# Order of VectorE's work in the DeltaNet groups of a two-layer streaming trunk: sums of a finished group ahead of the inverse's steps, last taps two steps sooner, L turned two steps later

## The chip, the cores and the metric

The kernel runs on one core of a Trainium2 chip. The metric is the device time of one execution in microseconds. Before the change it is 2770.26 us, the median of three runs (2769.66 to 2771.37).

## The reference, cut to what matters

The program is the forward pass of two layers over 256 tokens of width 2048, in float32. Layer 0 has forgetting attention and a convolution module side by side; layer 1 is a gated DeltaNet. Each layer ends with a SwiGLU block. Only the DeltaNet mixer matters for the change:

```python
proj = h @ w_in                                  # q, k, v, z and two gates
qkv = silu(causal_depthwise_conv(qkv, short_conv))        # 4 taps
q, k = l2_normalize(q) * 128 ** -0.5, l2_normalize(k)
lower = where(strict, einsum("nbhid,nbhjd->nbhij", kb, kc) * decay, 0)   # per chunk of 64
sol = triangular_solve(lower + eye, concat([vb, kb * exp(gcum)]))
# scan over the chunks: intra = (q k^T) * decay; o from state and intra
o = rms_norm(o, o_norm) * silu(z)
return o @ w_out
```

There are 32 value heads, which share 16 query and key heads in pairs.

## The kernel before

**Groups and chunks.** Every weight matrix is walked in *groups* of 512 output columns. A group accumulates in four PSUM banks acc[m], m = 0 to 3, of 128 columns each. Its contraction is cut into four *chunks* c = 0 to 3 of up to four tiles of 128 rows. Each weight chunk is loaded by DMA into `raw`. ScalarE rounds it to `w_hi` (L586) and VectorE subtracts to get the rest, `w_lo` (L1030), both in two halves, one chunk ahead of TensorE. TensorE multiplies w_hi with both parts of the activations (L1922, 16 matmuls of 512 columns in a chunk) and w_lo with the high part (L1915, 16 of 256 columns). In the last chunk it does so for m = 0, 1 first and then for m = 2, 3, so that acc[0] and acc[1] are done early.

**Sums.** When acc[m] is done, ScalarE copies its second half to `tmp[m % 2]` (L593) and VectorE adds the first half into `ut` or `gt` (L1036). This frees the bank: the next group's first matmul into acc[m] waits for it (`acc_free`), and ScalarE's copy for m waits for the sum of m-2. After the next group's first split VectorE multiplies the result by rstd (L1100).

**The DeltaNet stage.** The projections of the DeltaNet are made head set by head set (four sets of eight value heads). While the groups of one set of weights are multiplied, the delta rule of the set before is worked out between them. A round has six groups: z0, z1, q, k, v0, v1 (segment `in1`, three rounds); in the fourth round (`in1_last`) four groups of the output projection stand in place of q to v1. So "set 1" is the first such round. Each engine has a generator for the delta rule (`gdn_pe`, `gdn_act`, `gdn_dve`, `gdn_pool`) that is advanced by `tick` at fixed places of the main program: six times per chunk, 24 per group, 144 per round. `upto(clock, n)` means: what follows is issued at step n of the round. The steps of all engines are numbered alike, and the order of each engine's instructions is fixed when the program is built; semaphores alone set the time. A round's groups start at steps 0, 24, 48, 72, 96 and 120, their last chunks at 18, 42, 66 and so on.

**What the steps hold.** TensorE makes the norms (L2068), the products k k^T (L2076), from step 20 the scores k q^T (L2159, pair a of heads at step 20 + 2a), from step 27 the turned L (L2086), and from step 73 the turned v (L2094), the levels of the inverse (L2104, L2116, L2169), the products with the right-hand sides (L2126, L2132, L2138 with pairs at steps 118 and 120) and the outputs. VectorE masks L (L1548, pair a at step 15 + 2a) and the scores I (L1556, step 25 + 3a), inverts the 32-wide diagonal blocks in 33 steps from step 36 (L1634 to L1711; step 36 + n is its step n, and after n = 16 every second one is empty), subtracts from the right-hand sides vb (L1600, step 115 + a) and scales the outputs (L1606) and zs (L1613, step 135 + a). Before the inversion GpSimd writes L's diagonal blocks to memory and reads them back as `Lb` (L1748, L1752), once all four pairs of L are masked. ScalarE takes exponentials of the decays (L961, L971) and copies the turned L back (L1014).

**The last chunk of a group** on VectorE, in the order before: first half of the next split, a step, sum 0, a step, second half of the split, sum 1, three steps, sums 2 and 3, a step. ScalarE has its copies in the same pattern (`in_turn`).

**Short convolution.** The q, k and v groups get four taps with two half steps each (L1125, L1127), q = 0 to 7, in the next group's chunks 0 to 2: half step q at place h of chunk c with q = 4c + h - 2. They read `ut` and write `gt`. ScalarE's silu (L795) follows in the last chunk of that next group.

Of the kernel before, what the change touches and what calls it, by code (L numbers as in the profile page):

```python
# [151 lines left out]
def trunk(nc, x, norm_mix0, w_in0, fgate_bias0, conv_w0, conv_b0, conv_ln_g0, conv_ln_b0, w_out0,  # L152
# [14 lines left out]
    with ctx:  # L167
# [590 lines left out]
        def in_turn(steps, on, sum_, split):  # L758

            for n, m in enumerate((0, None, 1, None, 2, 3)):  # L760
# [6 lines left out]
                if on and n == 1:  # L767
                    split(1)

        def act_apart(act):  # L770

            act.sem_inc(act_mark, 1)
# [164 lines left out]
        def gdn_act(act, j):  # L937
            clock = [0]
            ends = isinstance(j, int) and j == SETS - 1
            if isinstance(j, int) and j == 0:  # L940
                act.wait_ge(gg_act, 5)
                act.wait_ge(gg_dve, 4)
                squares(act, 0)
            for n in range(4):
                yield from upto(clock, 4 + n)
                act.wait_ge(l2_pe, j + 1)
                q = n < 2
                nc.scalar.activation(qk_sq[:, n // 2, 2 * (n % 2):2 * (n % 2) + 2, :].rearrange("p a t -> p (a t)"),
                                     aux[n][:], ACT.Ln, bias=eps[:, 1:2] if q else eps[:, 0:1],
                                     scale=float(P) if q else 1.0).then_inc(l2_act, 1)  # L950
            for n, h in enumerate((1, 0)):
                yield from upto(clock, 8 + n)
                act.wait_ge(l2_act, 7 * j + 5)
                nc.scalar.activation(qk_sq[:, h], qk_sq[:, h], ACT.Exp, scale=-0.5).then_inc(l2_act, 1)

            for h in range(SV):
                yield from upto(clock, 10 + h)
                if h == 0:
                    act.wait_ge(gd_pool, NO * j + O_LMASK)
                row = bass.ds(SV * j + h, 1)  # L960
                nc.scalar.activation(L[:, h, 0], L[:, h, 0], ACT.Exp, scale=-1.0, bias=gate_cb[:, 0, row])  # L961
                last = nc.scalar.activation(L[:, h, 1:3], L[:, h, 1:3], ACT.Exp, scale=-1.0, bias=gate_cb[:, 1, row])  # L962
                if h % 2:
                    last.then_inc(gd_act[h // 2], 1)
            for h in range(SV):
                yield from upto(clock, 19 + (3 * h) // 2)
                if h == 0:
                    act.wait_ge(gd_pool, NO * j + O_IMASK)
                row = bass.ds(SV * j + h, 1)
                for n in range(3):  # L970
                    last = nc.scalar.activation(I[:, h, n], I[:, h, n], ACT.Exp, bias=gate_n[:, n, row])  # L971
                if h % 2:
                    last.then_inc(gd_act[h // 2], 1)
                if h % 2 == 0 and h >= 6:
                    lt_copy(act, j, h // 2 - 3)
            for a in range(1, SQ):
                yield from upto(clock, 30 + 3 * a)
                lt_copy(act, j, a)
            for a in range(SQ):
                yield from upto(clock, 95 + a - 2)  # L980
                y_copy(act, j, a, P_Y5, 96)
            for a in range(SQ):
                yield from upto(clock, 103 + a)
                y_copy(act, j, a, P_Y6, 64)
            for t, tk, need in ((0, 111, P_U0), (1, 119, P_V1)):
                for a in range(SQ):
                    yield from upto(clock, tk + a)
                    act.wait_ge(gd_pe[a], NP * j + need)
                    nc.scalar.activation(vb[:, 2 * a:2 * a + 2, t], aux[a][:, 0:2 * P].rearrange("p (b c) -> p b c", b=2),
                                         ACT.Copy).then_inc(gd_act[a], 1)  # L990
            for a in range(SQ):
                yield from upto(clock, 123 + a)
                act.wait_ge(gd_pe[a], NP * j + P_O)
                for q in range(4):
                    last = nc.scalar.activation(os_[:, a, q], aux[a][:, q * P:(q + 1) * P], ACT.Square,
                                                accum_out=o_ss[:, a, q:q + 1])
                last.then_inc(gd_act[a], 1)
            yield from upto(clock, 128)
            all_heads(act, gd_act, NA * (j + 1))
            nc.scalar.activation(o_rs[:], o_ss[:], ACT.Ln, bias=eps[:, 0:1], scale=1.0 / P).then_inc(rms_o, 1)  # L1000
            act.wait_ge(rms_o, 2 * j + 1)
            nc.scalar.activation(o_rs[:], o_rs[:], ACT.Exp, scale=-0.5).then_inc(rms_o, 1)
            yield from upto(clock, 136)
            if not ends:
                squares(act, j + 1)
            yield from upto(clock, 144)
# [16 lines left out]
        def vector_program(dve):  # L1023
# [17 lines left out]
            def room(here, before):  # L1041

                s, i, b, kind = here.s, here.i, here.b, here.g.kind
                if kind == "resid":
                    if not (isinstance(here.i, int) and resid_no(here) == 0):
                        dve.wait_ge(resid_added, 4 * resid_no(here))
                    if s.pair:
                        dve.wait_ge(h_ready, s.pair)
                    if s.name == "in1_last":
                        dve.wait_ge(conv_silu, s.silu + 2)  # L1050
                elif kind == "gate":
                    if not (isinstance(i, int) and i + s.pair == 0):
                        dve.wait_ge(h_prod, s.pair + i)
                elif kind == "up":
                    if not (isinstance(i, int) and i + s.pair == 0):
                        dve.wait_ge(h_ready, s.pair + i)
                    dve.wait_ge(resid_added, 4 * s.resid)
                elif kind == "glu_val" and i:
                    dve.wait_ge(glu_made, i)
                elif kind.startswith("gdn"):  # L1060
                    dve.wait_ge(resid_added, 4 * s.resid)
                    if before is not None and before.g.kind.startswith("gdn"):
                        dve.wait_ge(conv_silu, before.silu + 1)

            def place(here):
# [45 lines left out]
            def conv_step_of(here, q):  # L1111

                s = q // 2
                n0 = 4 * here.conv
                i, b = here.i, here.b - here.s.conv_of[0]
                j = i + 1 if here.s.name == "in1" else 0
                ct = (4 * j, 16 + 4 * j, 32 + 8 * j, 36 + 8 * j)[b]
                if s:
                    dve.wait_ge(sc_step, 2 * n0 + q - 1)
                else:  # L1120
                    dve.wait_ge(scaled, here.scaled + 1)
                for m in range(2 * (q % 2), 2 * (q % 2) + 2):
                    w = short_w[:, 3 - s, bass.ds(ct + m, 1)]
                    if s == 0:
                        last = nc.vector.tensor_scalar(gt[:, m], ut[:, m], w, None, ALU.mult)  # L1125
                    else:
                        last = nc.vector.scalar_tensor_tensor(gt[:, m, s:T], ut[:, m, 0:T - s], w, gt[:, m, s:T],  # L1127
                                                              ALU.mult, ALU.add)
                last.then_inc(sc_step, 1)
# [32 lines left out]
            def visit(here, before, kc):  # L1162
# [17 lines left out]
                for c in range(NCH):  # L1180
# [38 lines left out]
                        tick(steps, WOVEN(s, i, c, 1))  # L1219
                    if c < NCH - 1:  # L1220
                        for h in range(4):
                            q = 4 * c + h - 2
                            tick(steps, 1 if on else 0)
                            if taps and 0 <= q < 8:
                                conv_step_of(before, q)
                    else:
                        if g.kind == "fox2":
                            long_conv(s, i, b, c)
                        elif s.name in ("glu", "qkv"):
                            room(here, before)  # L1230
                            dst = place(here)
                            for m in range(GM):
                                sums(here, m, dst[:, m])
                                if m == 1:
                                    long_conv(s, i, b, c)
                        else:
                            room(here, before)
                            dst = place(here)
                            in_turn(steps, on, lambda m: sums(here, m, dst[:, m]), split)
                        if s.name == "qkv":  # L1240
                            conv_adds_dve(dve, *ADDS(12 * i + 4 * b + c))
                            tick(steps, WOVEN(s, i, c))
# [814 lines left out]
        def gdn_pe(pe, mm, tr, j):  # L2057
# [22 lines left out]
                pe.wait_ge(l2_dve, 2 * j + 2)  # L2080
                scores(pe, mm, j, a)
            for a in range(SQ):
                yield from upto(clock, 27 + 3 * a)
                pe.wait_ge(gd_dve[a], ND * j + D_I)
                for b in range(2):
                    last = tr(aux[a][:, fr(b)], L[:, 2 * a + b, 1], ident[:])  # L2086
# [202 lines left out]
```

## Time and profile before

| | |
|---|---|
| median of three runs | 2770.26 us |
| profiled execution, its own time | 2771.19 us |
| span of its trace | 2769.4 us |
| TensorE busy | 2709.0 us (98%) |
| VectorE busy | 1878.8 us (68%) |
| ScalarE busy | 1408.3 us (51%) |
| GpSimd busy | 526.2 us (19%) |
| mean granted clock of TensorE | 0.994 |

The time is within 2 us of the span, so a microsecond of the trace is one of the metric. A matmul record is as long as its way through the array; the next one starts before it ends. "Idle" in a row is the time from the end of the record before to the start of this one. The DeltaNet stage runs from about 1216 to 1928 us; its four rounds start at about 1216, 1393, 1569 and 1746 us.

### The profile page before, as it was taken

To read this page: it belongs to the slowest core of one execution; us is meant where nothing else is said; L and a number is where in the kernel's file an instruction comes from. 1 tells how busy PE (TensorE), PEld (TensorE's weight loads), DVE (VectorE), ACT (ScalarE), POOL (GpSimd) and SP (SyncE) were. 2 spreads that over 40 slices of the span, in tenths; PEclk is the share of its full clock that TensorE was granted. 3 is DMA by queue.
4 is the path that set the end of the run, shared out by engine and by line. 5 is a ranking of instruction groups with operands and counts; after the bars stand their busy time and mean duration, and the time that the engine had idled before them with its cause. 6 is when DMAs were issued, how large, how long until landed. Compare 5 with 4: busy or idle time off the path is not lost. (4 is left out here: it accounts for less than half of the span.)

```text
span 2769.4 us, 42717 instructions
## 1 busy us (share of the span) xinstructions
PE 2709.0 (98%) x15949; PEld 2367.9 (85%) x15949; DVE 1878.8 (68%) x2417; ACT 1408.3 (51%) x2142; POOL 526.2 (19%) x477
## 2 busy tenths in 40 slices
PE   8999999999999999999999999999999999999998
PEld 6887888888888888887878878878888888888887
DVE  5899675555555557878689787885765555555545
ACT  5577544444444444565573654745444444444444
POOL 0001342121211125211020110221521212101215
PEclk9999999999999999999999999999999999999999
DMA  6554455565555555555455554653556655555543
GB/s 204 193 187 150 140 183 187 192 189 190 186 194 183 193 179 187 185 208 178 153 192 171 183 171 148 222 183 131 195 189 187 193 186 191 188 186 194 183 172 132
DMA packets 246300, 502.14 MB, mean 181 GB/s; under 512 B 10976, under 2 KB 11593, under 8 KB 244873
## 3 DMA queue, kind: packets, MB, share of 16 engines
q1 hardware_dynamic: 237504, 473.99, 52.1%
q0 software_dynamic: 5840, 25.80, 2.8%
q8 instruction: 94, 1.54, 0.2%
q10 hardware_dynamic: 2808, 0.38, 0.1%
q14 instruction: 54, 0.43, 0.0%
HBM read 492.68 MB, written 7.45 MB: 181 GB/s over the span
## 5 line engine op out<-in xcount | busy, mean ns | idle before, releaser
L1030 DVE TENSOR_TENSOR w_lo<-raw,w_hi 128x1024 fp32r<-128x1024 f32 (+1 forms) x912 | 1147.2, 1293 | 667.7 <-ACT w_hi L586 666.0
L586 ACT ACTIVATE w_hi<-raw 128x1024 fp32r<-128x1024 f32 (+1 forms) x912 | 908.0, 1039 | 900.1 <-PE acc L1915 893.6
L1922 PE MATMUL acc<-xs,w_hi 128*128 128x512 f32 x5120 | 1273.6, 396 | 27.4 <-DVE ut L1036 12.5
L1922 PEld LDWEIGHTS acc<-xs,w_hi 128*128 128x128 f32 x5120 | 934.6, 189 | 217.9 <-issue 20.6
L1915 PEld LDWEIGHTS acc<-xs,w_lo 128*128 128x128 f32 x5120 | 665.2, 191 | 34.9 <-DVE w_lo L1030 5.6
L1915 PE MATMUL acc<-xs,w_lo 128*128 128x256 f32 x5120 | 684.2, 283 | 3.1 <-DVE w_lo L1030 3.1
L1922 PE MATMUL acc<-hs,w_hi 128*128 128x512 f32 x1920 | 469.0, 393 | 3.7 <-DVE hs L1479 1.9
L1922 PEld LDWEIGHTS acc<-hs,w_hi 128*128 128x128 f32 x1920 | 352.6, 190 | 71.0 <-issue 2.1
L593 ACT ACTIVATE tmp<-acc 128x256 f32<-128x256 f32 x448 | 169.1, 383 | 265.2 <-PE acc L1915 210.0
L1915 PEld LDWEIGHTS acc<-hs,w_lo 128*128 128x128 f32 x1920 | 251.4, 191 | 12.5
L1915 PE MATMUL acc<-hs,w_lo 128*128 128x256 f32 x1920 | 255.3, 283 | 0.0
L506 POOL TENSOR_TENSOR ut<-gt,ut 128x1024 f32<-128x1024 f32 x22 | 52.9, 2406 | 835.7 <-DVE ut L1100 835.7
L1036 DVE TENSOR_TENSOR ut<-acc,tmp 128x256 f32<-128x256 f32 x336 | 134.1, 421 | 101.5 <-ACT tmp L593 98.3
L484 POOL TENSOR_TENSOR xT<-xT,ut 128x256 f32 (+1 forms) x140 | 107.0, 787 | 489.3 <-DVE ut L1036 489.3
L1127 DVE SCALAR_TENSOR_TENSOR gt<-ut,short_w,gt 128x255 f32<-128x255 f32 (+2 forms) x192 | 80.6, 475 | 0.1
L493 POOL TENSOR_TENSOR sq_one<-xT 128x256 f32 (+1 forms) x60 | 70.8, 1180 | 8.0 <-POOL sq_acc L495 5.5
L495 POOL TENSOR_TENSOR sq_acc<-sq_acc,sq_one 128x256 f32<-128x256 f32 x60 | 69.9, 1166 | 4.7
L514 POOL TENSOR_TENSOR hs<-ut,hs 128x1024 f32 (+1 forms) x22 | 68.3, 3106 | 5.4 <-POOL hs L511 5.4
L1100 DVE TENSOR_TENSOR ut<-ut,rstd 128x1024 f32<-128x1024 f32 x48 | 61.2, 1274 | 0.0
L1036 DVE TENSOR_TENSOR gt<-acc,tmp 128x256 f32<-128x256 f32 x96 | 38.3, 421 | 30.6 <-ACT tmp L593 29.5
L610 ACT ACTIVATE gt<-gt 128x1024 f32<-128x1024 f32 x22 | 23.4, 1062 | 55.0 <-DVE gt L1100 55.0
L1425 ACT ACTIVATE prod<-u_pad,conv_w 128x256 f32<-128x256 f32 x120 | 49.9, 504 | 2.1 <-DVE conv L1437 1.2
(300 smaller groups left out, 1454.1 us busy)
## 6 DMA issues: line engine op xcount, KB each, us to landing
raw<-in_w_in SPq DMA_DIRECT2D x136, 1024.0 KB, 5.2
raw<-in_w_gate SPq DMA_DIRECT2D x88, 1024.0 KB, 5.2
raw<-in_w_up SPq DMA_DIRECT2D x88, 1024.0 KB, 5.2
raw<-in_w_down SPq DMA_DIRECT2D x64, 1024.0 KB, 5.0
raw<-in_w_out SPq DMA_DIRECT2D x48, 1024.0 KB, 5.1
raw<-in_w_down SPq DMA_DIRECT2D x32, 768.0 KB, 4.4
L<-g_rows POOLq DMA_DIRECT2D x4, 1536.0 KB, 9.2
I<-g_rows POOLq DMA_DIRECT2D x4, 1536.0 KB, 6.5
```

The source lines that it names most:

```text
L484: nc.gpsimd.tensor_tensor(row, row, ut[:, m], ALU.add).then_inc(resid_added, 1)
L493: nc.gpsimd.tensor_tensor(sq_one[:], row, row, ALU.mult).then_inc(sq_made, 1)
L495: nc.gpsimd.tensor_tensor(sq_acc[:], sq_acc[:], sq_one[:], ALU.add).then_inc(sq_added, 1)
L514: nc.gpsimd.tensor_tensor(hb[:, bass.ds(4 * i, 4), 1, :], ut[:], hi.bitcast(F32), ALU.subtract).then_inc(h_ready, 1)
L586: nc.scalar.activation(w_hi[:, c % 2, k], raw[:, c, k], ACT.Copy).then_inc(hi_ready, 2 if kc == 1 else 1)
L593: nc.scalar.activation(tmp[:, m % 2], acc[:, m, T:2 * T], ACT.Copy).then_inc(tmp_ready, 1)
L1030: nc.vector.tensor_tensor(w_lo[:, c % 2, k], raw[:, c, k], w_hi[:, c % 2, k].bitcast(F32), ALU.subtract).then_inc(lo_ready, 2 if kc == 1 e ...
L1036: nc.vector.tensor_tensor(dst, acc[:, m, 0:T], tmp[:, m % 2], ALU.add).then_inc(acc_free, 1)
L1100: nc.vector.tensor_tensor(dst, dst, rstd[:].unsqueeze(1).to_broadcast([P, 4, T]), ALU.mult)\
L1127: last = nc.vector.scalar_tensor_tensor(gt[:, m, s:T], ut[:, m, 0:T - s], w, gt[:, m, s:T], ALU.mult, ALU.add)
L1915: last = mm(acc[:, m, T:2 * T], w_lo[:, c % 2, k, cols], r[:, kk, 0], start=False, stop=end, skip_group_check=True)
L1922: mm(acc[:, m, :], w_hi[:, c % 2, k, cols], r[:, kk], start=kk == 0, stop=end, skip_group_check=True)
```

## The change

A new helper for VectorE puts sums 2 and 3 ahead of the steps that stood before them, and sum 0 ahead of the first step. ScalarE keeps `in_turn`. TensorE turns L two steps later and ScalarE copies it back at its steps 31, 34, 37 and 40 (before: 28, 33, 36, 39). The taps of v0 in the group v1 (the last of a round) start two steps sooner. In front of a group's sums the wait for the silu of the group before is kept only after a z group; the first taps of a group wait instead for the silu of the group before the one they work on.

```diff
+        def sums_in_turn(steps, on, sum_, split):
+            sum_(0)
+            tick(steps, int(on))
+            if on:
+                split(1)
+            tick(steps, int(on))
+            sum_(1)
+            tick(steps, int(on))
+            sum_(2)
+            sum_(3)
+            tick(steps, 3 * int(on))
...
-                if h % 2 == 0 and h >= 6:
-                    lt_copy(act, j, h // 2 - 3)
-            for a in range(1, SQ):
-                yield from upto(clock, 30 + 3 * a)
+            for a in range(SQ):
+                yield from upto(clock, 31 + 3 * a)
                 lt_copy(act, j, a)
...
-                    if before is not None and before.g.kind.startswith("gdn"):
+                    if before is not None and before.g.kind.startswith("gdn_z"):
                         dve.wait_ge(conv_silu, before.silu + 1)
...
                     dve.wait_ge(scaled, here.scaled + 1)
+                    if not (isinstance(here.i, int) and here.silu == 0):
+                        dve.wait_ge(conv_silu, here.silu)
...
-                            q = 4 * c + h - 2
+                            q = 4 * c + h - (0 if on and b == len(s.groups) - 1 else 2)
...
-                            in_turn(steps, on, lambda m: sums(here, m, dst[:, m]), split)
+                            sums_in_turn(steps, on, lambda m: sums(here, m, dst[:, m]), split)
...
-                yield from upto(clock, 27 + 3 * a)
+                yield from upto(clock, 29 + 3 * a)
                 pe.wait_ge(gd_dve[a], ND * j + D_I)
```

## Rows read from the trace of the kernel before

**Rows 1.** The page's busy times: busy us (share of the span) xinstructions.
```profile
PE 2709.0 (98%) x15949; PEld 2367.9 (85%) x15949; DVE 1878.8 (68%) x2417; ACT 1408.3 (51%) x2142; POOL 526.2 (19%) x477
```

**Rows 2.** TensorE's waits: engine, line, waited for: us, times, longest.
```profile
PE acc L1922 <- DVE ut L1036: 12.5, 17, 1.6
...
PE aux L2086 <- DVE I L1556: 3.8, 4, 1.0
```

**Rows 3.** Timeline of TensorE, set 1: start us, us, instruction, idle before.
```profile
1254.04 0.44 PE L2086 MATMUL aux<-ident,L 128*128 128x128 f32 x2 [0.93 <-DVE I L1556]
...
1273.73 2.32 PE L1922 MATMUL acc<-xs,w_hi 128*128 128x512 f32 x8
1277.64 2.11 PE L1922 MATMUL acc<-xs,w_hi 128*128 128x512 f32 x8 [1.59 <-DVE ut L1036]
...
1295.22 1.22 PE L1915 MATMUL acc<-xs,w_lo 128*128 128x256 f32 x8 [0.58 <-DVE w_lo L1030]
...
1300.29 1.17 PE L1922 MATMUL acc<-xs,w_hi 128*128 128x512 f32 x4 [1.06 <-DVE ut L1036]
1301.67 2.11 PE L1922 MATMUL acc<-xs,w_hi 128*128 128x512 f32 x8 [0.20 <-DVE ut L1036]
```

**Rows 4.** Windows, VectorE alone, set 1: stretch, length, busy (instructions), clock, DMA.
```profile
1271.90:1302.80 30.90, 30.50 (x42) 1.00 0.47 144
```

**Rows 5.** Timeline of VectorE, last chunk of z0, set 1.
```profile
1244.69 0.95 DVE L1548 TENSOR_TENSOR L<-aux,L 128x768 f32<-128x768 f32 x1
1247.51 1.23 DVE L1030 TENSOR_TENSOR w_lo<-raw,w_hi 128x1024 fp32r<-128x1024 f32 x1 [1.87 <-ACT w_hi L586]
...
1248.98 0.95 DVE L1548 TENSOR_TENSOR L<-aux,L 128x768 f32<-128x768 f32 x1
```

**Rows 6.** Timeline of TensorE, first chunks of z1, set 1.
```profile
1248.56 0.59 PE L2159 MATMUL aux<-qk_in 128*128 128x256 f32 x2
...
1256.22 1.09 PE L1922 MATMUL acc<-xs,w_hi 128*128 128x512 f32 x4
```

**Rows 7.** Timeline of VectorE around the inversion's first steps, sets 1 to 3.
```profile
1265.10 0.17 DVE L1634 TENSOR_TENSOR prod<-XTb,Lb 128x4 f32<-128x4 f32 x1 [3.43 <-DMA Lb<-l_diag]
...
1271.93 0.37 DVE L1634 TENSOR_TENSOR prod<-XTb,Lb 128x196 f32<-128x196 f32 x1 [0.67 <-ACT zs L795]
...
1446.33 1.23 DVE L1030 TENSOR_TENSOR w_lo<-raw,w_hi 128x1024 fp32r<-128x1024 f32 x1 [1.03 <-ACT w_hi L586]
1448.76 0.36 DVE L1634 TENSOR_TENSOR prod<-XTb,Lb 128x196 f32<-128x196 f32 x1 [1.20 <-ACT zs L795]
...
1623.17 1.22 DVE L1030 TENSOR_TENSOR w_lo<-raw,w_hi 128x1024 fp32r<-128x1024 f32 x1 [0.33 <-ACT w_hi L586]
```

**Rows 8.** Timeline of GpSimd: DMA issues of Lb, sets 1 and 2.
```profile
1260.09 1.07 POOL L1752 DMA_DIRECT2D Lb<-l_diag  x2 [4.40 <-DMA l_diag<-L]
...
1434.18 1.07 POOL L1752 DMA_DIRECT2D Lb<-l_diag  x2 [2.02 <-DMA l_diag<-L]
```

**Rows 9.** Timeline of VectorE, last chunk of v0, set 1.
```profile
1359.97 0.42 DVE L1036 TENSOR_TENSOR ut<-acc,tmp 128x256 f32<-128x256 f32 x1
1360.30 1.07 DVE L1600 TENSOR_TENSOR vb<-vb,aux 128x256 f32<-128x256 f32 x3
1362.46 0.90 DVE L1036 TENSOR_TENSOR ut<-acc,tmp 128x256 f32<-128x256 f32 x2 [1.09 <-ACT tmp L593]
```

**Rows 10.** Timeline of TensorE, last chunk of v0, set 1.
```profile
1360.48 1.05 PE L2138 MATMUL aux<-vb,XT 128*128 128x128 f32 x8
```

**Rows 11.** Timeline of TensorE, start of set 2.
```profile
1393.65 1.16 PE L1922 MATMUL acc<-xs,w_hi 128*128 128x512 f32 x4 [0.86 <-DVE ut L1036]
1395.03 1.20 PE L1922 MATMUL acc<-xs,w_hi 128*128 128x512 f32 x4 [0.21 <-DVE ut L1036]
```

**Rows 12.** Timeline of VectorE, group v1 of set 1.
```profile
1375.51 1.23 DVE L1030 TENSOR_TENSOR w_lo<-raw,w_hi 128x1024 fp32r<-128x1024 f32 x1 [6.32 <-ACT w_hi L586]
...
1392.43 0.74 DVE L1613 SCALAR_TENSOR_TENSOR zs<-aux,vec,zs 128x512 f32<-128x512 f32 x1
```

**Rows 13.** Timeline of GpSimd and of VectorE, start of set 2.
```profile
1397.47 3.24 POOL L1733 TENSOR_SCALAR_AFFINE_SELECT L<-L 128x1024 f32<-128x1024 f32 x2 [0.83 <-DMA L<-g_rows]
...
1399.68 2.11 DVE L1100 TENSOR_TENSOR ut<-ut,rstd 128x1024 f32<-128x1024 f32 x1
```

## The prediction

> **What bounds the kernel now.** I read the busy times first: TensorE is busy 98% of the span [rows 1], so only its gaps can be won. The list of waits then says what the gaps are. The change can touch two of its entries: 12.5 us on VectorE's sums (17 waits) and 3.8 us on VectorE's masked scores I (4 waits) [rows 2]. TensorE's timeline puts all of them in the DeltaNet stretch, where they repeat by set (176.8 us apart). The idle figure understates them, since a matmul's modelled end lies 0.39 us behind its start while the next one could start after 0.23; I count from start to start (16 large matmuls 3.65 us, four 0.91). In set 1 [rows 3]:
> - A, first turning of L at 1254.04: 1.1 us (0.93 idle + 0.16).
> - B, start of q after z1: m=2 starts 3.91 us after m=0 instead of 1.83: 2.1 us.
> - C, w_lo of q's last quarter: 0.58 + 0.16 = 0.7 us.
> - D, start of k after q: 1.06 + 0.16 = 1.2 us on m=0, and 1.38 instead of 0.91 us from m=0 to m=1: 1.7 us.
> - E, start of the next set's z0 after v1: 0.86 + 0.16 = 1.0, then again 0.5 for m=1: 1.5 us [rows 11].
>
> So about 7 us a set in three sets; in set 4 there are only A, a small D (0.4 and 0.2 idle) and a wait of 5.9 us for ScalarE's work on saved outputs, which follows VectorE's chain like D does.
>
> The last view is VectorE's own. Between 1271.90 and 1302.80 it is busy 30.50 of 30.90 us [rows 4]. B, C and D are therefore one thing: TensorE waits three times for one full queue, from inverse step i=7 of z1's last chunk to the sums of q.
>
> **B, C, D: sums ahead of steps.** The new order is S0, step, split, step, S1, step, S2, S3, three steps: the same instructions, in another order. At B, S2 no longer stands behind two further steps (0.6 and 1.1 us), so TensorE gets m=2 some 1.5 us sooner. But VectorE's sum of work up to D is unchanged. In q's last chunk the inverse has only two pieces (a reduction of 1.13 us and the final copies). Old: reduction, S0, split, S1. New: S0, reduction, split, S1. S0 comes 1.13 us sooner and S1 at the same time, and m=1 waits for S1. What B gives, C and the m=1 of D take back: the start of m=1 at 1301.67 [rows 3] stays tied to VectorE's chain. Net of this edit here: zero, plus whatever moves the start of the chain. Bounds: 2.1 us a set gained if nothing of B is handed on, none lost.
>
> **The start of that chain.** It begins at the later of two events: VectorE gets the diagonal blocks Lb back by DMA and works through i=1 to 6; or ScalarE has written zs and copied tmp. In set 1 the first wait ends at 1265.10 and the second at 1271.93 after 0.67 us of idle time. In set 2 the idle time is 1.03 before the split and 1.20 before the step; the 1.20 returns in sets 3 and 4, and the idle time before the split is 0.33 and 0.93 there [rows 7].
>
> The new order delays the blocks. In z0's last chunk the old order has L's third mask product at 1244.69, in the idle time before the split that waits for w_hi until 1247.51, and the fourth at 1248.98 [rows 5]. In the new order the third stands behind the split: 1247.51 + 1.14 = 1248.65, done at 1249.60. Then S1 (1249.52), S2, S3. S3 waits for ScalarE's copy, which waits for S1: about 1250.40. The fourth product starts at 1250.75 instead of 1248.98: 1.77 us later. GpSimd's DMAs of L wait for all four, so Lb lands 1.77 us later. TensorE's scores of pair 2 need the third product: they start at 1249.65 instead of 1248.56 [rows 6], 1.1 us lost, of which 0.3 comes back because m=2 waited there already. Against this the turning of L, two steps later, stands behind 16 small matmuls (1.9 us): I is ready at about 1254.3, TensorE is there at 1255.6, and A's 1.1 us are gone. Together TensorE reaches chunk 1 at 1255.8 instead of 1256.22 [rows 6]: 0.4 us gained. ScalarE copies L at its steps 31, 34, 37, 40, each behind the turning, in time it now spends idle (3.2 to 3.9 us before its w_hi); next reader is the turning of v at step 73. Cost zero; if a copy did hold up a w_hi, 0.4 us.
>
> Set 1: Lb +1.77, less 0.67 of idle = +1.1 us at D. Set 2: 1.77 against 2.23 of idle, so ScalarE decides: -0.4, +0.2 since S0 needs tmp, not only zs, = -0.2. Set 3: 1.77 - 1.53 = +0.2. Set 4: -0.2. Sum **+0.9 us**. Bounds: -1.6 (four times 0.4, no delay of Lb passed on) and +7.1 (four times 1.77). I take the middle course since each idle time is there to be read.
>
> **v0 to v1, the right-hand sides.** The last chunk of v0 carries VectorE's four subtractions from vb, which TensorE's next products need. Old: pair 0 before the split, pairs 1 to 3 from 1360.30, before S2, which waits until 1362.46 for tmp [rows 9]. New: pair 0 starts when the split is done, 1359.97; then S1; pair 1 at 1360.64, done 1361.06; S2, S3; pairs 2 and 3 behind S3, near 1363.5 and 1363.8. TensorE's products start at 1360.48 [rows 10]; that of pair 1 wants its input at 1360.88 and waits 0.2 us; pair 2 is wanted at 1363.45 and comes at 1363.9: 0.5 us. In all 0.7 us a set, four sets: **+2.8 us**. Bounds 0 and 1.1 a set (the whole of one w_lo split).
>
> **v1 to z0 (E): taps two steps sooner, silu wait gone.** Taps of v0 start two steps sooner, in a stretch where VectorE idles 6.32 us before 1375.51 [rows 12]; two of them leave the chunk in front of the boundary (2 x 0.8 us). They now also wait for the silu of k, issued a group earlier: nothing. The silu of v0 then starts near 1388.8 instead of 1390.09. VectorE: zs of pairs 0 to 2 from 1387.75, split to 1390.9, S0 to 1391.2, zs of pair 3 (before: ahead of S0, at 1392.43 [rows 12]), split to 1393.0, S1 done 1393.42. TensorE wants m=0 at 1392.6 and m=1 at 1393.54: both are there. The 1.5 us of E go in each of the three boundaries: **-4.5 us**. Bounds 0 and -4.5. What is late next is ScalarE's w_hi for the next chunk, with over 2 us to spare. Elsewhere the relaxed wait frees nothing: VectorE's silu waits are in z1, where the wait stays.
>
> Behind that boundary VectorE's product with rstd takes 2.11 us instead of 1.22 beside GpSimd's mask of L [rows 13]. Mask and DMA keep their time while VectorE comes 1.5 us sooner, so another instruction is slowed; about 1 us of slack before the next w_lo covers it. The Trainium skill (SBUF — State Buffer, "SBUF: two separate sides") calls the shared pair an exclusive lock that whichever starts first holds for a whole instruction. By that rule a block of up to one mask would come in one piece; the trace's 2.11 us are less than one of the two masks (1.6 us) and the product (1.22) together, so it agrees in direction only. If such blocks ate the 1.5 us at each boundary, the sum would be that of the third rival.
>
> **Sum.** +0.9 + 2.8 - 4.5 = -0.8 us. The profiled execution took 2771.19 us (span 2769.40), so it would take 2770.4; on the median of 2770.26 the forecast is **2769.5 us**.
>
> **Rivals.**
> 1. *VectorE's chain is not what holds D.* Then B, C and D go as well (4.5 us in three sets, 1.1 in set 4: 14.6), with A's 0.4 four times: 14.6 + 1.6 + 4.5 - 2.8 = 17.9, 2752.4 us. For it: 12.5 us of the waits name the sums. Against: 30.50 of 30.90 us busy. Chance 0.10.
> 2. *The added waits don't come.* If third product and right-hand sides are in time, A gives all its 1.1 us (four times) and the rest of those edits costs nothing: 4.4 + 4.5 = 8.9, 2761.4 us. It takes the second half of w_hi about a microsecond sooner; nothing moves it. Chance 0.15.
> 3. *E is handed on to the next set*, by the port shared with GpSimd or by L's masks: +3.7, 2774.0 us, still within 0.2%. Chance 0.10.
> 4. *Slower: Lb lands late in every set.* The blocks go out to memory and back among the weight loads; in set 1 that first leg made GpSimd wait 4.40 us, in set 2 2.02 [rows 8]. If a start 1.77 us later meets such a load in sets 2 to 4, Lb is 1.77 + 2.38 = 4.15 late there and the idle times cover 2.23, 1.53 and 2.14: 6.6 more. 6.6 + 1.1 + 2.8 - 4.5 = +6.0, 2776.3 us. It decides from a landing over about 2 us later. Against: sets 2 to 4 all show the short leg. Chance 0.15.
>
> **How the numbers follow.** The forecast has the remaining 0.50, with a range of its own of 2766 to 2773. A measurement of this kernel can tell 0.2%, 5.5 us, from no change. Faster by more: rivals 1 and 2, 0.25. Slower by more: rival 4 but for its lower part, 0.12. Same: 0.63. The range 2759 to 2776 leaves out rival 1 and the upper half of rival 4.
>
> **What would show it.** In the changed trace: no wait for ut at the start of z0; the wait for I at L2086 gone, one for L at L2159 (pair 2) of about 1 us in its place; m=2 of q no longer late, but longer waits for w_lo in q and for m=1 of k; new waits at L2138 for vb; VectorE without idle time from the end of z1 to the end of q. A shorter distance from one set's start to the next by 1 us in sets 2 and 3, and none in set 1. I am wrong if m=1 of k starts earlier against the chain's first step, if Lb's landing moves by other than 1.8 us, or if E remains.

## The result: half a per cent slower, and where the time went

The changed kernel takes 2782.73 us (median of six runs, 2779.49 to 2784.37) against 2770.52 us for the kernel before (six runs): a ratio of 1.0046, interval 1.0035 to 1.0056. The forecast was 2769.5 us with a range of 2759 to 2776. The profiled execution took 2782.68 us, 11.5 more than that of before, with a span of 2780.9 us and a granted clock of 0.992.

TensorE's waits of the changed kernel, in the columns of [rows 2] (L1928, L1935, L2151 and L2172 are L1915, L1922, L2138 and L2159 of before; VectorE's w_lo, sums, mask of L and first step are now at L1041, L1047, L1561 and L1647):

```profile
PE acc L1928 <- DVE w_lo L1041: 15.9, 13, 2.8
...
PE acc L1935 <- DVE ut L1047: 4.1, 4, 1.3
PE aux L2172 <- DVE L L1561: 4.1, 4, 1.0
...
PE aux L2151 <- DVE vb L1613: 1.3, 4, 0.3
```

The sums' 12.5 us are down to 4.1 and the wait for I is gone, but there are 15.9 us on w_lo where before there were 3.1. TensorE's timeline of set 1 has the two largest of them in z1's last chunk, just ahead of place B, and at place C. At B itself the 16 matmuls from 1277.44 now follow one another without a wait:

```profile
1250.05 0.67 PE L2172 MATMUL aux<-qk_in 128*128 128x256 f32 x2 [1.02 <-DVE L L1561]
...
1272.05 1.54 PE L1928 MATMUL acc<-xs,w_lo 128*128 128x256 f32 x8 [1.94 <-DVE w_lo L1041]
1273.39 3.27 PE L1935 MATMUL acc<-xs,w_hi 128*128 128x512 f32 x8
...
1277.44 3.82 PE L1935 MATMUL acc<-xs,w_hi 128*128 128x512 f32 x16
...
1298.55 1.22 PE L1928 MATMUL acc<-xs,w_lo 128*128 128x256 f32 x8 [1.92 <-DVE w_lo L1041]
...
1396.84 2.02 PE L1935 MATMUL acc<-xs,w_hi 128*128 128x512 f32 x8
```

The last row is the start of set 2: no wait there, where [rows 11] had 0.86 and 0.21 us.

VectorE's timeline, with the rows that answer to [rows 5] and [rows 7]:

```profile
1247.81 1.23 DVE L1041 TENSOR_TENSOR w_lo<-raw,w_hi 128x1024 fp32r<-128x1024 f32 x1 [2.75 <-ACT w_hi L586]
1248.95 0.95 DVE L1561 TENSOR_TENSOR L<-aux,L 128x768 f32<-128x768 f32 x1
...
1251.08 0.95 DVE L1561 TENSOR_TENSOR L<-aux,L 128x768 f32<-128x768 f32 x1
...
1269.08 0.17 DVE L1647 TENSOR_TENSOR prod<-XTb,Lb 128x4 f32<-128x4 f32 x1 [7.00 <-DMA Lb<-l_diag]
...
1269.36 1.22 DVE L1041 TENSOR_TENSOR w_lo<-raw,w_hi 128x1024 fp32r<-128x1024 f32 x1
...
1270.78 1.21 DVE L1041 TENSOR_TENSOR w_lo<-raw,w_hi 128x1024 fp32r<-128x1024 f32 x1
```

The fourth mask product starts at 1251.08 instead of 1248.98. Of these 2.10 us 0.32 lie ahead of the set's norms; the other 1.78 are the forecast's 1.77. But the first step, which needs Lb, then waits 7.00 us instead of 3.43. VectorE takes its instructions in order, so the w_lo splits behind that step wait too, and TensorE waits for them. From the first use of Lb to q's sum 1 it is 1265.10 to 1301.19 before, 36.1 us, and 1269.08 to 1304.52 after, 35.4: the chain is as long as it was and starts 4 us late.

GpSimd's timeline, set 1 and set 2 (rows as in [rows 8]; the idle time in front of Lb's issue is that of the way out, from the last l_diag DMA to its receipt):

```profile
1253.13 4.65 POOL L1761 DMA_DIRECT2D l_diag<-L  x8 [14.73 <-issue]
1261.97 1.07 POOL L1765 DMA_DIRECT2D Lb<-l_diag  x2 [4.20 <-DMA l_diag<-L]
...
1431.90 4.64 POOL L1761 DMA_DIRECT2D l_diag<-L  x8 [14.38 <-DVE L L1561]
1441.31 1.07 POOL L1765 DMA_DIRECT2D Lb<-l_diag  x2 [4.76 <-DMA l_diag<-L]
```

In set 2 the way out now costs 4.76 us instead of 2.02. The chain of work that ended last, followed through set 1 of the changed kernel (start, us, what), names the whole detour:

```profile
1251.08 0.96 DVE L L1561
...
1253.13 4.06 POOL l_diag L1761 x7
1257.19 4.20 DMA l_diag<-L
...
1261.97 0.53 POOL Lb L1765
1262.51 6.55 DMA Lb<-l_diag
...
1269.08 0.17 DVE prod L1647
```

It repeats in all four sets. The chain of before can't be set against it for sets 1 to 3: the profile follows it back only to 1741.87 us. In set 4, where it exists, it has no DMA of Lb.

**The balance, from the distances between TensorE's landmarks in each set** (after less before, us):

| stretch | set 1 | set 2 | set 3 | set 4 | sum | forecast |
|---|---|---|---|---|---|---|
| norms (L2068) to turned v (L2094) | +3.00 | +2.76 | +2.65 | +3.84 | +12.3 | +0.9 |
| turned v to outputs (L2145): right-hand sides | +0.87 | +0.88 | +0.88 | +0.94 | +3.6 | +2.8 |
| outputs to the next norms: E | -1.56 | -1.55 | -1.56 | | -4.7 | -4.5 |

The sum is +11.2 us; with 0.3 that lie ahead of set 1's norms it is the 11.5 between the two profiled executions. One term is wrong, the first.

**What the first term is made of.** Two quantities, each read from GpSimd's and VectorE's timelines: how much later the l_diag DMAs leave, counted from the set's norms, and how long it then takes until VectorE's first use of Lb (the travel).

| | set 1 | set 2 | set 3 | set 4 |
|---|---|---|---|---|
| DMAs leave later, after less before | 1.78 | 1.76 | 1.77 | 1.77 |
| travel, before | 14.1 | 12.2 | 13.5 | 12.9 |
| travel, after | 16.0 | 16.1 | 16.0 | 17.2 |
| first use of Lb later | 3.7 | 5.7 | 4.3 | 6.1 |
| of it lost (row 1 of the balance) | 3.0 | 2.8 | 2.7 | 3.8 |
| covered by idle time | 0.7 | 2.9 | 1.6 | 2.2 |

The leaving is the forecast's 1.77 us in every set, and the cover is the forecast's 0.67, 2.23, 1.53 and 2.14 us but for 0.7 in set 2. What the sum had at zero is the change of travel: 1.9 to 4.3 us.

### The profile page after: what moved, and what is told of

The parts are those of the page before. It is cut to its first block, busy times and chain, and to the rows that moved or that the text cites. A ratio compares the mean times of both kernels' runs of the same rounds, so it can differ in the third digit from the quotient of the medians.

```text
span 2780.9 us, 42748 instructions
## 1 busy us (share of the span) xinstructions
PE 2713.9 (98%) x15949; PEld 2372.7 (85%) x15949; DVE 1877.8 (68%) x2417; ACT 1409.4 (51%) x2142; POOL 520.1 (19%) x477
## 4 chain that ended last, share of the span: by engine, by line
PE 81%; DVE 10%; ACT 4%; DMA 2%; issue 2%; POOL 1%; ACTq 0%; DVEq 0%; POOLq 0%
PE acc L1935 50%; PE acc L1928 26%; DVE w_lo L1041 3%; DVE conv L1450 1%; ACT w_hi L586 1%; DVE conv L1411 1%; DMA Lb<-l_diag 1%; DMA l_diag<-L 1%; PE aux L2182 1%; POOL l_diag L1761 1%; PE aux L2081 1%; ACT L L975 0%; PE aux L2117 0%; DVE ut L1047 0%; PE aux L2151 0%
## 5 line engine op out<-in xcount | busy, mean ns | idle before, releaser
L1041 DVE TENSOR_TENSOR w_lo<-raw,w_hi 128x1024 fp32r<-128x1024 f32 (+1 forms) x912 | 1144.1, 1289 | 662.2 <-ACT w_hi L586 660.8
L1935 PE MATMUL acc<-xs,w_hi 128*128 128x512 f32 x5120 | 1274.3, 396 | 19.9 <-ACT w_hi L586 11.8
L1935 PEld LDWEIGHTS acc<-xs,w_hi 128*128 128x128 f32 x5120 | 938.0, 190 | 206.5 <-issue 13.1
L1928 PEld LDWEIGHTS acc<-xs,w_lo 128*128 128x128 f32 x5120 | 666.7, 191 | 51.0 <-DVE w_lo L1041 21.4
L1928 PE MATMUL acc<-xs,w_lo 128*128 128x256 f32 x5120 | 685.7, 284 | 15.9 <-DVE w_lo L1041 15.9
L1935 PE MATMUL acc<-hs,w_hi 128*128 128x512 f32 x1920 | 469.1, 393 | 3.7 <-DVE hs L1492 1.9
L1935 PEld LDWEIGHTS acc<-hs,w_hi 128*128 128x128 f32 x1920 | 352.6, 190 | 70.9 <-issue 2.1
L1928 PEld LDWEIGHTS acc<-hs,w_lo 128*128 128x128 f32 x1920 | 251.4, 191 | 12.6
L1928 PE MATMUL acc<-hs,w_lo 128*128 128x256 f32 x1920 | 255.3, 283 | 0.0
L1047 DVE TENSOR_TENSOR ut<-acc,tmp 128x256 f32<-128x256 f32 x336 | 133.8, 419 | 104.6 <-ACT tmp L593 101.3
L1047 DVE TENSOR_TENSOR gt<-acc,tmp 128x256 f32<-128x256 f32 x96 | 38.2, 419 | 30.7 <-ACT tmp L593 29.5
```

What stands on the lines that cost most here:

```text
L1041: nc.vector.tensor_tensor(w_lo[:, c % 2, k], raw[:, c, k], w_hi[:, c % 2, k].bitcast(F32), ALU.subtract).then_inc(lo_ready, 2 if kc == 1 e ...
L1047: nc.vector.tensor_tensor(dst, acc[:, m, 0:T], tmp[:, m % 2], ALU.add).then_inc(acc_free, 1)
L1928: last = mm(acc[:, m, T:2 * T], w_lo[:, c % 2, k, cols], r[:, kk, 0], start=False, stop=end, skip_group_check=True)
L1935: mm(acc[:, m, :], w_hi[:, c % 2, k, cols], r[:, kk], start=kk == 0, stop=end, skip_group_check=True)
```

## The experiments

The theory was that the new order makes L's blocks leave 1.8 us later and that they then travel among the 1 MB weight loads, which makes them later still. The rivals were that the order of sums and steps costs VectorE time of its own, that one of the other edits (turning, taps, silu wait) does it, and that the added waits for L and vb do. Each time is the median of 4 to 10 executions; the kernel before, run beside each of them, took 2770.2 to 2770.6 us.

**The order undone, or only L's mask moved back.** `order_off` is the changed kernel with the old helper:

```diff
-                            sums_in_turn(steps, on, lambda m: sums(here, m, dst[:, m]), split)
+                            in_turn(steps, on, lambda m: sums(here, m, dst[:, m]), split)
```

`mask_early` keeps the new order and has L's mask products at earlier steps:

```diff
-                yield from upto(clock, 15 + 2 * a)
+                yield from upto(clock, (15, 17, 18, 20)[a])
```

> The changed kernel with the order of sums and steps of the kernel before (in_turn for VectorE); the earlier taps, the relaxed silu wait and the later turning of L stay. Both theories: the whole loss goes, since both hang on the order. By terms against the kernel before: the three starts of sets 2 to 4 -1.5 each if the earlier silu alone suffices (S0 at about 1391.9 instead of 1393.1) or -0.5 each if the sums' place ahead of the last zs is needed; L turned later -0.7 in set 1 and -1.1 in sets 2 to 4; no loss at the right-hand sides. 2762 us, or 2765 us in the second case.

> The changed kernel, but VectorE's mask products of L for pairs 2 and 3 stand at its steps 18 and 20 instead of 19 and 21, so that they are made at about the times of the kernel before. Theory 1 (the late Lb: in the changed kernel the DMAs of L's diagonal blocks leave 2 us later, meet the weight loads, land 4 to 8 us late, and VectorE's queue with w_lo is blocked behind the step that reads Lb): the DMAs leave and land as before (wait for Lb at most 3.5 us), TensorE has no wait of over 1 us for w_lo in z1 and no clock dip, the wait for L at the scores of pair 2 is gone. By terms against the kernel before: start of sets 2 to 4 -4.7, right-hand sides +3.5, L turned later -3.5, in all about -4.7: 2766 us. Theory 2 (the new order of sums and steps itself costs in the chain from z1 to k, whatever Lb does): the loss stays, 2777 us or more. Rival 3: the clock dips come from the order and stay: 2772 us.

Measured: `order_off` 2762.58 us, ratio 0.9972 (0.9961 to 0.9982); `mask_early` 2766.03 us, 0.9985 (0.9975 to 0.9994). Two numbers in VectorE's mask bring 16.7 us back, with the new order still there; Lb's DMAs wait 2 to 4 us between the legs again. In `mask_early` norms to turned v is 0.9 us shorter than before in each set, so sums ahead of steps is not what costs. Nor does it gain: with the old order the same stretch is 1.3 us shorter. TensorE still waits 8.8 us for w_lo in `mask_early` (longest 1.9), so not all of the 15.9 come from Lb. And the 16.7 us are not all Lb's: the third product is sooner too, and with it the wait for L of 1.0 us a set is gone.

**The delay alone, in the kernel before.** `late_gp` adds two fills of GpSimd in front of its l_diag DMAs, `late_gp1` one, and nothing else:

```diff
+            for n in range(2):
+                pool.memset(X[:, 5:8], 0.0).then_inc(held, 1)
+                pool.wait_ge(held, 2 * j + n + 1)
```

> The kernel before, its order untouched on TensorE, VectorE and ScalarE; only GpSimd fills a part of X (768 columns) twice before it issues the DMAs of L's diagonal blocks, which then leave some 1.6 to 1.9 us later in all four sets. Theory 1: both legs meet the weight loads, the first use of Lb comes 4 to 8 us later, VectorE's w_lo of z1's last chunk is late, and the kernel is 8 to 12 us slower: 2778 to 2782 us. Rival (a late start passes on one to one, as in my prediction): Lb 1.8 us later, covered by idle time but for 1.1 us in set 1 and 0.2 in set 3: 2772 us. Theory 2 (the order alone): no loss beyond that, 2772 us.

> Like the run with two fills by GpSimd ahead of the DMAs of L's diagonal blocks, but with one: they leave 0.8 us later than in the kernel before instead of 1.5. Theory (what counts is on which side of a weight load's start the two legs fall): in set 1 the reads of Lb leave 0.1 us behind the load at 1260.8 instead of 0.7 ahead and take 7.3 us instead of 5.0; in sets 2 to 4 the writes end 1 us behind the start of a load instead of 0.2, GpSimd waits 4.5 us instead of 2 between the legs, and Lb lands 4 to 5 us later. Per set +3.1, +2.8, +2.1, +2.1: 2780 us, most of the loss of the doubled delay. Rival (loss in proportion to the delay): half of 13.4 us or less, 2777 us at most; rival of the prediction (one to one, covered by idle time): 2770.5 us.

Measured: 2783.84 us, 1.0043 (1.0029 to 1.0057), and 2781.72 us, 1.0041 (1.0027 to 1.0055). Counted from the norms the DMAs leave 1.3 us later with two fills and 0.5 with one. Norms to turned v is longer by 3.1, 2.9, 2.7 and 4.0 us with two and by 2.6, 2.5, 2.5 and 3.7 with one, and the other stretches keep their length. A later start of GpSimd's DMAs alone makes a loss of this size, 1.8 us above the upper end of what was expected, and well under half of the delay does nearly the same. With one fill they travel 17.0, 17.1, 17.2 and 18.4 us. GpSimd's timeline of `late_gp1`, set 2:

```profile
1428.13 0.74 POOL L1746 MEMSET X<- 128x768 f32 x1 [12.11 <-DVE L L1549]
1429.17 4.66 POOL L1752 DMA_DIRECT2D l_diag<-L  x8 [0.29 <-POOL X L1746]
1439.03 1.07 POOL L1756 DMA_DIRECT2D Lb<-l_diag  x2 [5.20 <-DMA l_diag<-L]
```

Over these two delays it is a step and not a slope: loss in proportion (2777 us at most) falls, and the expected 2780 was 2 us low.

**The loads lightened.** `light_after` is the changed kernel with four weight loads of sets 1 to 3, those around Lb's trip, cut to 32 columns of one tile of the 1 MB (it leaves those weights out); set 4 keeps its loads.

```diff
+                    if here.s.name == "in1" and (here.b, c) in ((1, 3), (2, 0), (2, 1), (2, 2)):
+                        col = bass.ds(g.col + g.step * here.i, 32)
+                        sp_e.dma_start(raw[:, c, 0:1, 0:32], w[r0:r0 + P, col].rearrange("(k p) n -> p k n", p=P))\
+                            .then_inc(raw_in[c], 16)
+                        continue
```

> The changed kernel, but in the three rounds of the segment in1 four weight loads (the last chunk of z1 and the first three of q) bring 32 columns of 128 rows instead of 1 MB, so part of the product with the weights is made from old contents of raw; the fourth round keeps its loads and is the control. Theory 1: with these loads gone Lb's two legs are short: GpSimd waits about 2 us between them, Lb is first used about 5 us after its issue or sooner, VectorE's wait for it is 3.5 us or less in sets 1 to 3 and 7 us or more in set 4; the rounds lose 0.3 to 1.1 us each at the chain instead of 2.7 to 3.0: 2774 to 2776 us. Rival (the DMAs are slow by themselves when they leave late, or GpSimd is held up by VectorE): waits of 7 us stay in all four sets, 2782 us.

Measured: 2774.48 us, 1.0014 (1.0004 to 1.0023). GpSimd's timeline, set 2 and set 4:

```profile
1429.84 4.66 POOL L1766 DMA_DIRECT2D l_diag<-L  x8 [14.39 <-DVE L L1566]
1436.39 1.07 POOL L1770 DMA_DIRECT2D Lb<-l_diag  x2 [1.89 <-DMA l_diag<-L]
...
1782.31 4.66 POOL L1766 DMA_DIRECT2D l_diag<-L  x8 [14.39 <-DVE L L1566]
1791.80 1.08 POOL L1770 DMA_DIRECT2D Lb<-l_diag  x2 [4.84 <-DMA l_diag<-L]
```

And VectorE's, the first step of the same two sets:

```profile
1440.90 0.17 DVE L1652 TENSOR_TENSOR prod<-XTb,Lb 128x4 f32<-128x4 f32 x1 [1.77 <-DMA Lb<-l_diag]
...
1799.63 0.17 DVE L1652 TENSOR_TENSOR prod<-XTb,Lb 128x4 f32<-128x4 f32 x1 [8.03 <-DMA Lb<-l_diag]
```

The travel is 10.9, 11.1, 11.3 and 17.3 us: 5 short without the loads, unchanged in the set that keeps them. Norms to turned v is within 0.1 us of before in sets 1 to 3 and 4.0 longer in set 4. The loads are the cause of the longer travel, shown by removing them; which of the four does it this run can't say. It also prices the third product: TensorE's wait for L (4.1 us over the four sets) is still there, and sets 1 to 3 are 1.0 us longer than in `mask_early`, where it is gone. Of the 15.8 us by which this stretch differs between the changed kernel and `mask_early` about 4 are therefore that wait, and about 12 are Lb.

**Each other edit alone, in the kernel before.** `taps_only` has the taps and the two silu waits, `turn_only` the later turning with its copies, `order_only` the new order (each the lines of the change's diff for it).

> The kernel before with only the earlier taps in v1 and the relaxed silu wait (order of sums and turning of L untouched). By the trace of the run with the old order the three starts of sets 2 to 4 lose their 1.5 us each and nothing else changes: -4.6 us, 2765.9 us. Rival (the gain at the starts needs the later turning of L or the new order too): -1.5 us or less, 2769 us.

> The kernel before with only L turned two steps later (TensorE's steps 29, 32, 35, 38, ScalarE's copies 31 to 40). The wait for I goes; how much of its 1.1 us is left at the start of k depends on what VectorE's chain starts from: 0.7 us in set 1, where Lb decides, 1.1 to 1.3 in sets 2 to 4, where ScalarE's silu of zs decides, which TensorE's progress moves: -4.2 to -5.3 us, 2765.2 to 2766.3 us. Rival (what is gained at A is all waited off at D, since VectorE is the bound): no gain, 2770 us.

> The kernel before with only the new order of sums and steps. Late Lb +12 us and right-hand sides +3.5 us as in the changed kernel; the turning of L keeps its place, so its gain is missing, but where Lb's landing decides it would be swallowed anyway; of the 4.6 us at the starts of sets 2 to 4 between none and all, since the last zs stands behind sum 0 here too, but silu and its wait stay late. 2781 to 2786 us, 2784 us in the middle. If instead the order alone costs clearly less than the changed kernel (under 2779 us), the loss needs the later turning of L, and my account is wrong.

Measured: `taps_only` 2765.55 us, 0.9981 (0.9971 to 0.9990); `turn_only` 2765.67, 0.9987 (0.9978 to 0.9997); `order_only` 2787.32, 1.0063 (1.0046 to 1.0079). The taps take 1.6 us from each of the three boundaries and touch nothing else. Turning takes 1.3 us a set from sets 2 to 4; in set 1 of its profiled execution Lb was read 0.7 us ahead of a load, landed late, and that set lost 1.1. The order alone costs more than the whole change, and 3.3 us more than the middle of what was expected (1.3 above its upper end): without the earlier silu it gains nothing at the boundaries (30.10 us from the outputs to the next norms, before 30.07).

**The rest of the working order.** `mask_rhs_early` is `mask_early` with the four subtractions from vb a step sooner:

```diff
-                yield from upto(clock, 115 + a)
+                yield from upto(clock, 114 + a)
```

`step_first` is `order_off` with the first step of a last chunk's sums ahead of the wait for the silu (the 0 leaves out the step that stood there):

```diff
+                            tick(steps, int(on))
...
-                            in_turn(steps, on, lambda m: sums(here, m, dst[:, m]), split)
+                            in_turn(steps, on, 0, lambda m: sums(here, m, dst[:, m]), split)
```

`mask_step` is `step_first` with L's mask products at steps 15, 17, 18 and 19, which lets the DMAs leave 4.3 us sooner, counted from the norms, than in `order_off` or `step_first`.

> The changed kernel with the mask products of L at steps 15, 17, 18, 20 as in the run before, and the subtractions from the right-hand sides one step sooner (114 to 117), so that pair 0 stands ahead of the split again and pair 2 ahead of the sums 2 and 3. Expected: the 0.87 us a set at the right-hand sides shrink to 0.2 or less: 2766.0 - 2.7 = 2763.3 us. If the sums' new place gained anything at B and D that its side costs hid, the time would lie clearly under the 2762.6 us of the old order (2759 us or less); if it gains nothing there, as my prediction says, it lies at 2763 to 2764.5 us.

> The changed kernel with the old order of sums, in which VectorE's first step of a last chunk stands ahead of the wait for room (the silu of z0) instead of behind it, so that inverse step i=7 fills the 1.2 us of idle time before the sums of z1. Theory (VectorE's chain from the first use of Lb to the sum 1 of q is 35.4 us of work, and the idle time in it is all that can be saved): set 1 nothing (there Lb's landing decides), sets 2 to 4 0.7 us each, since the step takes 0.7: 2762.6 - 2.0 = 2760.5 us. Rival (ScalarE's tmp for sum 0 decides there, or TensorE's wait at D comes from elsewhere): no gain, 2762.6 us.

> The fastest version so far (old order, first step ahead of the wait for room), with VectorE's mask products of L at steps 15, 17, 18, 19, so that all of L is masked before the split that waits for w_hi, 3.4 us sooner. Theory (the side of a weight load decides): the writes now meet the load one earlier and the reads leave behind the next one, so that Lb lands within 1 us of where it does now, and the time stays: 2759 to 2761 us. Rival (Lb lands 3.4 us sooner): set 1 gains up to 2 us, the other sets little, since zs decides there: 2757.5 us or less.

Measured: 2763.45 us, 0.9977 (0.9968 to 0.9987); 2759.78, 0.9963 (0.9951 to 0.9976); 2760.10, 0.9961 (0.9947 to 0.9976). At the right-hand sides the loss falls from 0.87 us to between 0.13 and 0.17 in sets 1 to 3, and the new order then stands 0.9 us above `order_off`, which the intervals can't tell apart: with Lb, masks and right-hand sides in time it still gains nothing. `mask_step` shows the step from the other side: GpSimd waits 3.9 to 5.2 us between the legs, the travel is 16.2 to 18.3 us. Against `order_off` it grew by 2.8 us in set 1 and by 4.6 to 5.8 in the others, so of the head start of 4.3 us 1.5 are left in set 1 and less than nothing in sets 2 to 4. `step_first` and `mask_step` are level, and both beat the kernel before by 0.4% and the changed one by 0.8%. In the profiled execution of `step_first`, set 1 again had a late Lb (read 0.4 us ahead of a load, first use 7.8 us later) and took 2764.25 us, so the placing is not safe there either.

**When does the trip cost more?** The trip has two legs, and the start of a weight load (1 MB, issued by SyncE) is read off against each. A row is read from the positions in which the runs happened to put the trip, not from a run made for it. SyncE's timeline, of the kernel before and then of the changed one, the load next to set 2's way out:

```profile
1431.98 0.37 SPq L437 DMA_DIRECT2D raw<-in_w_in  x1
```

```profile
1434.94 0.37 SPq L437 DMA_DIRECT2D raw<-in_w_in  x1
```

Before, the last l_diag DMA of set 2 is issued at 1427.51 + 4.06 = 1431.57 (the chain above has the 4.06), 0.4 us ahead of the load. After, it is issued at 1431.90 + 4.06 = 1435.96, 1.0 us behind one. Over all sets of all 13 kernels (us; "+" is ahead of the load's start), but for sets 1 to 3 of `light_after`, whose loads are small:

| way out: last issue | wait for it | where |
|---|---|---|
| +0.4 | 1.9 to 2.3 | before 2 to 4, taps_only 2 to 4; sets 2 and 4 of order_off, mask_early, turn_only, mask_rhs_early, step_first |
| +0.4 | 2.9 to 3.4 | set 3 of the same five |
| +0.05 | 3.9 to 4.5 | set 1 of these seven |
| -0.2 to -2.0 | 3.9 to 5.4 | all sets of after, order_only, late_gp, late_gp1, mask_step; light_after 4 |

| way back: issue | until first use | where |
|---|---|---|
| +0.7 to +1.2 | 4.6 to 5.0 | set 1 of before, order_off, mask_early, taps_only, mask_rhs_early |
| +0.4 to +0.7 | 7.2 to 7.8 | turn_only 1; step_first 1 |
| 0.0 to -1.4 | 6.1 to 9.5 | all sets of after, order_only, late_gp, late_gp1, mask_step; light_after 4 |
| -2.1 to -2.5 | 5.3 to 6.9 | before 2 to 4, taps_only 2 to 4; sets 2 and 4 of the five |
| -3.0 to -3.5 | 4.6 to 5.9 | set 3 of the five |

So before, sets 2 to 4 had 0.4 us to spare on the way out, and set 1 nothing. The same lead gives 1.9 and 3.4 us, so the border isn't sharp. While a load runs, a window of the changed kernel shows 319 GB/s; 1 MB at that rate is 3.3 us, by estimate. The way out loses up to 3.5 us against its shortest (1.9). The way back takes 4.3 to 4.5 us beside the small loads of `light_after`, and loses 2 to 3.5 us in most rows, but 3.8 in set 4 of `late_gp1` and 5 in set 3 of `mask_step`, so one load's length is not its limit. The Trainium skill (DMA: Bandwidth & Descriptors, "Queues, rings and completion order") says that each DMA engine takes turns between its queue rows and drains a whole packet of one before it switches. A step of about one load's length for a small transfer behind a large one would fit most rows; no run here shows which packets take turns, so what happens inside the engines stays argued. That the loads do it is shown by `light_after`, and that a shift of 0.5 us is enough by `late_gp1`.

## Why the prediction was wrong, step by step

- **"Lb lands 1.77 us later": wrong, and this is the step that failed.** The fourth product, third product and leaving are right to 0.1 us. The landing is that plus the travel, and the travel was taken as fixed. It grew by 1.9, 3.9, 2.5 and 4.3 us. With these in the forecast's own formula (delay less its idle times) the term is 3.0 + 3.4 + 2.7 + 3.9 = 13.1 us instead of 0.9, against 12.3 measured.
- **Rival 4 had the mechanism and too small a price.** It saw that [rows 8] has two lengths of the way out, 4.40 and 2.02 us. It charged only that leg, and not set 1, whose way out was long already. The way back grew too: in set 1 from 5.0 to 7.1 us, which is all of that set's miss. Its "from a landing over about 2 us later" was the wrong measure too: what decides is where the issue stands to a load, and there were 0.4 us to spare. The evidence against it, "sets 2 to 4 all show the short leg", was read as a property of the leg. It was one of its place: these sets are alike, so all four move together.
- **The sums' place gains nothing (B, C, D): right.** D follows VectorE's chain, whose length from Lb's first use to sum 1 did not shrink by more than the idle time in it, and `mask_rhs_early` shows no gain of the order with Lb in time. Rival 1 falls.
- **E, 1.5 us at each boundary: right (1.56)**, from taps and silu wait alone. Rival 3 falls. The 1.6 us that the prediction gives one of GpSimd's masks at [rows 13] is a mean of two unlike ones: they take 1.17 and 2.07 us, and the longer lies beside VectorE's product of 2.11. So its comparison with the exclusive lock doesn't hold as worked out, and no run here settles it. In the changed kernel the two no longer meet in sets 2 to 4: the product takes 1.22 us there.
- **Right-hand sides, 0.7 us a set: 0.87.** The waits come (0.33 at L2151 and the shift of the products), and rival 2 falls.
- **Turning: right.** The wait for I is gone and one for L of 1.02 us (forecast 1.1) stands in its place; alone the turning is worth 1.3 us in the sets where Lb is in time.
- **The signs named beforehand were the useful part**: "I am wrong if Lb's landing moves by other than 1.8 us". It moved by 3.7 in set 1 and by 4.3 to 6.1 in the others. The distance from one set's start to the next was to stay in set 1 and shrink by 1 us in sets 2 and 3; it grew by 2.3, 2.1 and 2.0. Another, VectorE without idle time from the end of z1 to the end of q, held only behind a hole of 7 us.

## What to carry to other kernels

A DMA round trip of small blocks beside a stream of large loads had no fixed length in this kernel: read it in every repetition against the start of the nearest load, and price a shift of its issue by the worst place that it can land in, since here the cost was a step and all sets took it together. Before work is moved ahead in an in-order queue, ask which product that feeds such a trip now stands behind it; here two mask products one step sooner were worth 16.7 us, about 12 of them by that trip. Where the receiver waits at the head of its engine's queue, the landing is paid by all that stands behind.

## What the runs showed of the hardware that was not expected

TensorE's granted clock fell after the new waits. Windows of the changed kernel (stretch, length, busy of PE, PEld, DVE, ACT and POOL, granted clock, DMA share, GB/s), the first just behind the wait of 1.94 us that ends at 1272.05, the second after it:

```profile
1273.39:1276.50 3.11, 3.11 (x9) 2.45 (x9) 3.00 (x8) 1.04 (x2) 0.00 (x0) 0.56 0.90 319
1276.50:1280.00 3.50, 3.50 (x21) 3.04 (x20) 3.46 (x8) 2.28 (x4) 0.00 (x0) 1.00 0.40 105
```

Eight large matmuls take 3.27 us instead of 2.00, mostly at the lower of the clock's two levels (1.2 of 2.4 GHz), and the same happens behind the 1.92 us at 1298.55 (3.25 us). Behind a wait of 1.72 us in set 2 and one of 1.59 us in [rows 3] the clock stays at 1.00. Here it costs nothing that shows: behind the first dip TensorE waits for VectorE again (1.92 us at 1298.55), and from there to the turned v it takes 8.4 us, as it did before (1295.22 to 1303.62) with the waits of D in that stretch.

The travel of one and the same round trip ranged from 10.9 to 18.4 us over these kernels, of which GpSimd's issue of its ten DMAs is 5.7 (4.65 and 1.07 in the rows above).
